# A Strassen-tiled decoder block: the last three output pairs as plain products in three token spans, and raw quarters of the merged tiles in a buffer of their own

**Profile.** One profiled execution on the slowest core, in us unless ns is written; L12 is line 12 of the kernel. 1 busy time (PEld: TensorE's weight loads), 2 busy tenths in 40 slices (PEclk: granted clock), 3 DMA queues, 4 the chain that ended last, 5 costly groups with the idle time before them and its releaser, 6 DMA issues.

```text
span 2959.6 us, 39315 instructions; the slowest of 8 cores (2953.3 to 2959.6 us)
## 1 busy us (share of the span) xinstructions
PE 2796.4 (94%) x14250; PEld 1281.0 (43%) x14250; DVE 1771.8 (60%) x2356; ACT 483.3 (16%) x707; POOL 332.9 (11%) x632
## 2 busy tenths in 40 slices
PE   0999999999999999999999999999999999999980
PEld 0444444444444444444444444444444443444430
DVE  7854555544564556644544443434789999855556
ACT  4501111111111110111111111111211111211110
POOL 0001111011101111111111100011111111000000
PEclk9999999999999999999999999999999999999995
DMA  9558789797878778898999977757977789788859
GB/s 272 110 93 143 121 123 138 118 143 122 133 122 153 121 124 128 116 142 126 128 166 161 165 132 132 131 123 210 290 222 216 212 235 294 178 174 174 174 137 347
DMA packets 153498, 484.50 MB, mean 164 GB/s; under 512 B 13536, under 2 KB 62048, under 8 KB 136416
## 3 DMA queue, kind: packets, MB, share of 16 engines
q0 software_dynamic: 79168, 283.16, 59.9%
q1 hardware_dynamic: 74144, 198.83, 21.0%
HBM read 628.08 MB, written 136.97 MB: 258 GB/s over the span
## 4 chain that ended last, share of the span: by engine, by line
PE 92%; DVE 3%; DMA 2%; SPq 1%; issue 1%; ACT 0%; DVEq 0%; ACTq 0%
PE ps L376 88%; PE ps L402 2%; DMA BIG<-x 1%; PE ps L467 1%; DVE BIG L637 1%; DVE BIG L1037 1%; SPq L1055 1%; DMA BIG<-gate_hold 1%; PE ps L371 0%; DVE SV L637 0%; SPq L1089 0%; DVE STG L1030 0%; DVE WR L637 0%; DVE SV L971 0%; DVE WR L640 0%
## 5 line engine op out<-in xcount | busy, mean ns | idle before, releaser
L376 PE MATMUL ps<-BIG,WR 128*128 128x512 bf16 x12320 | 2703.4, 379 | 10.7 <-DVE WR L640 7.2
L376 PEld LDWEIGHTS ps<-BIG,WR 128*128 128x128 bf16 x12320 | 1199.3, 98 | 1469.0 <-issue 18.5
L637 DVE TENSOR_TENSOR WR<-WR 128x2048 bf16<-128x2048 bf16 (+1 forms) x396 | 403.3, 1041 | 38.0 <-PE ps L371 38.0
L637 DVE TENSOR_TENSOR BIG<-ps,SV 128x512 f32<-128x512 f32 x292 | 194.6, 687 | 336.6 <-PE ps L376 324.9
L1208 POOL DMA_DIRECT2D WR<-win x300 | 159.0, 532 | 1701.9 <-PE ps L376 1609.7
L640 DVE TENSOR_TENSOR WR<-WR 128x2048 bf16<-128x2048 bf16 (+1 forms) x264 | 274.2, 1039 | 0.0
L371 PE MATMUL ps<-hh,WR 128*128 128x16 bf16 x1536 | 262.1, 171 | 0.0
L605 ACT ACTIVATE SV<-ps 128x512 f32<-128x512 f32 x132 | 78.8, 597 | 1102.8 <-PE ps L376 985.6
L727 DVE TENSOR_TENSOR SV<-SV,ps 128x512 f32<-128x512 f32 x132 | 90.5, 686 | 265.7 <-ACT SV L629 265.5
L637 DVE TENSOR_TENSOR SV<-ps,SV 128x512 f32<-128x512 f32 x216 | 143.8, 687 | 85.6 <-PE ps L376 79.5
L735 DVE TENSOR_TENSOR SV<-SV,ps 128x512 f32<-128x512 f32 x132 | 90.4, 685 | 170.5 <-PE ps L376 170.5
(11 more groups left out here) (84 smaller groups left out, 803.3 us busy)
## 6 DMA issues: line engine op xcount, KB each, us to landing
WR<-win POOLq DMA_DIRECT2D x300, 512.0 KB, 7.1
wbr_half<-wbr POOLq DMA_DIRECT2D x64, 512.0 KB, 12.7
WR<-wbr_half POOLq DMA_DIRECT2D x128, 256.0 KB, 7.4
BIG<-x SPq DMA_DIRECT2D x27, 1024.0 KB, 16.3
gate_hold<-BIG SPq DMA_DIRECT2D x27, 1024.0 KB, 5.8
WR<-wo POOLq DMA_DIRECT2D x52, 512.0 KB, 11.2
BIG<-gate_hold SPq DMA_DIRECT2D x17, 1024.0 KB, 12.1
ys_hold<-STG SPq DMA_DIRECT2D x16, 896.0 KB, 11.9
```

Source lines behind the costliest of these rows:

```text
L376: ins = t.matmul(bank(g, name)[:, 0:TH], w[:, k * 128:(k + 1) * 128], operand(g, m, k), start=fresh and k == 0, stop=k == K - 1, skip_grou ...
L637: return v.tensor_tensor(out=out, in0=in0, in1=in1, op=ALU.add)
```

**Starting point.**

| what | value |
|---|---|
| time, median of 3 runs (lowest) | 2967.25 us (2964.54) |
| the profiled execution | 2961.16 us |
| its span, slowest core | 2959.6 us |
| TensorE busy | 2796.4 us (94%) |
| VectorE busy | 1771.8 us (60%) |
| DMA, mean over the span | 164 GB/s |

**Reference program.**

```python
def rmsnorm(x, w):
    xf = x.astype(jnp.float32)
    y = xf * lax.rsqrt(jnp.mean(xf * xf, axis=-1, keepdims=True) + NORM_EPS)
    return (y * w.astype(jnp.float32)).astype(x.dtype)

...
def reference(x, norm_w, w_in, pool_w, pool_scale, conv_w, conv_b, gate_b, w_branch, w_out, final_norm_w):
    b, s, d = x.shape
    for l in range(DEPTH):
        h = rmsnorm(x, norm_w[l])
        proj = jnp.einsum('bsd,de->bse', h, w_in[l])
        u_p, z_p, u_c, b_c, c_c, z_c, g_logit = jnp.split(proj, SPLIT_POINTS, axis=-1)
        y_pool = causal_multiscale_pool(u_p, pool_w[l], pool_scale[l]) * jax.nn.silu(z_p)
        y_conv = causal_gated_shortconv(u_c, b_c, c_c, conv_w[l], conv_b[l]) * jax.nn.silu(z_c)
        ys = jnp.stack([y_pool, y_conv], axis=2)
        br = jnp.einsum('bsnc,ncd->bsnd', ys, w_branch[l])
        gates = jax.nn.sigmoid(g_logit.reshape(b, s, N_BRANCHES, d) + gate_b[l])
        merged = jnp.sum(gates * br, axis=2)
        x = x + jnp.einsum('bsd,de->bse', merged, w_out[l])
    return rmsnorm(x, final_norm_w)
```

**Patch.**

- Pairs 13, 14 and 15 leave the seven-product scheme. Each is done as eight plain products of quarters, and all three first for tokens 0 to 511 (span 0), then for 512 to 767 (span 1), then for 768 to 1023 (span 2). After each span the squares are summed and the inverse root is made for these tokens; all 16 pairs are scaled and sent for a span while the next one is multiplied. Pairs 0 to 12 are read back span by span, into tiles of BIG that the products have left.
- The plain products need the raw quarters 12 and 21 of merged, which the scheme overwrote. They are now made in 2 KB (per partition) of PW and stored to `raw_hold`; the tiles M7 and M6 are written from there. Quarter 12 comes back into the place of M1 and quarter 21 into that of M5. The weights of the three pairs are staged to DRAM as bf16 ahead of time.
- The norm's weight is put on by ScalarE before a pair is stored; the last scaling is one multiplication.

```diff
-GROUPS += [("wl", _n) for _n in range(3)] + [("wh", _n) for _n in range(3)] + [("wo", _n) for _n in range(3, 16)]
+GROUPS += [("wl", _n) for _n in range(3)] + [("wh", _n) for _n in range(3)] + [("wo", _n) for _n in range(3, 13)]
 NG = len(GROUPS)
+SPANS = [(0, TH), (TH, TH + TH // 2), (TH + TH // 2, T)]
+LAST_PAIRS = (13, 14, 15)
+DIRECT_SEM = (4, 5, 6, 7, 12, 13)
+ITEMS = 4 * 13
...
+        def back_pair(n, f):
+            if f == 0:
+                if n < 8:
+                    return CELLS[:, 2 * n:2 * n + 2, M6 * HALF:(M6 + 2) * HALF]
+                return CELLS[:, 2 * (n - 8):2 * (n - 8) + 2, 0:2 * HALF]
+            if f == 1 and n < 8:
+                return CELLS[:, 2 * n:2 * n + 2, M7 * HALF:(M7 + 1) * HALF]
+            cell, at = (2 + n, 0) if f == 1 else (n, M6)
+            return CELLS[:, cell, at * HALF:(at + 2) * HALF].rearrange("q (c t) -> q c t", c=2)
+
+        def span_pair(n, f):
+            lo, hi = SPANS[f]
+            if n >= 13:
+                return XR[n % 3][:, 0:2 * T].rearrange("q (c t) -> q c t", c=2)[:, :, lo:hi]
+            return back_pair(n, f)
+
+        def held(dram, n, f):
+            lo, hi = SPANS[f]
+            return dram[n].rearrange("q (c t) -> q c t", c=2)[:, :, lo:hi]
+
+        FINAL_ORDER = [13, 14, 15] + list(range(13))
+        BATCHES = [[range(0, 4), range(4, 8), range(8, 13)], [range(0, 8), range(8, 13)],
+                   [range(0, 4), range(4, 8), range(8, 12), range(12, 13)]]
+        BACK_SEM = [[0, 1, 2], [3, 14], [8, 9, 10, 11]]
+
+        def back_batch(n, f):
+            i = [n in b for b in BATCHES[f]].index(True)
+            return BACK_SEM[f][i], len(BATCHES[f][i])
+
+        OTHER = 4 * (PLACE[NG - 2] // 2)
+        SAME = 4 * (PLACE[NG - 1] // 2)
+        DW = [{w: WR[:, (OTHER + RAW[w]) * WSLOT:(OTHER + RAW[w] + 1) * WSLOT] for w in RAW},
+              {"11": PW[:, 0:2048], "21": shared(0, 2048), "12": shared(1, 2048), "22": shared(2, 2048)},
+              {w: WR[:, (SAME + RAW[w]) * WSLOT:(SAME + RAW[w] + 1) * WSLOT] for w in RAW}]
+        DW_ORDER = ("11", "21", "12", "22")
+
+        def dir_bank(f, r, ch):
+            base = 4 * (NG % 2)
+            return ps[(base + 2 * r + ch) % 8]
+
+        def sum_bank(f):
+            return ps[(4 * (NG % 2) + 6) % 8 + f % 2]
+
+        FACCS = [STGf[:, 0:TH], STGf[:, TH:TH + HALF], STGf[:, TH + HALF:2 * TH]]
+        FMEAN = [SV[:, 0:TH], SV[:, 3 * TH:3 * TH + HALF], SV[:, 4 * TH + HALF:5 * TH]]
+        FROOT = [SV[:, TH:2 * TH], SV[:, 3 * TH + HALF:4 * TH], SV[:, 5 * TH:5 * TH + HALF]]
+        FRS = [SV[:, 2 * TH:3 * TH], SV[:, 4 * TH:4 * TH + HALF], SV[:, 5 * TH + HALF:6 * TH]]
+
+        RAW_QUARTERS = [PW[:, 0:TH], PW[:, TH:2 * TH]]
...
+                        t.wait_ge(m_raw, 60)
+                    if n == 0 and m == M1:
                         t.wait_ge(m_tiles, 15)
                     if DIRECT < 9:
...
-            t.wait_ge(facc_made, 16 * 4)
-            t.wait_ge(ones_set, 2)
-            t.wait_ge(c22_made, NG)
-            t.wait_ge(c11_made, NG)
-            for th in range(2):
-                ins = t.matmul(ps[th][:, 0:TH], ones, FACC[th], start=True, stop=True)
-            ins.then_inc(pe_fsum, 1)
+            def span_sum(f):
+                lo, hi = SPANS[f]
+                t.wait_ge(facc_made, ITEMS + 6 * (f + 1))
+                t.wait_ge(ones_set, 2)
+                if f < 2:
+                    t.wait_ge(c21_made, NG)
+                    t.wait_ge(c11_made, NG)
+                else:
+                    t.wait_ge(fmean_made, 1)
+                t.matmul(sum_bank(f)[:, 0:hi - lo], ones2, FACCS[f], start=True, stop=True).then_inc(pe_fsum, 1)
+
+            for f in range(3):
+                lo, hi = SPANS[f]
+                for r in range(3):
+                    for ch in range(2):
+                        if f == 0 and r < 2:
+                            t.wait_ge(c22_made, NG - 1)
+                        elif f == 0:
+                            t.wait_ge(c22_made if ch == 0 else d2_made, NG)
+                        else:
+                            t.wait_ge(xn_made, ITEMS + 6 * (f - 1) + 2 * r + ch + 1)
+                        for half in range(2):
+                            if f == 0 and half == 0:
+                                t.wait_ge(w_in[DIRECT_SEM[2 * r + ch]], 16 * (TURNS[DIRECT_SEM[2 * r + ch] // 4] + 2))
+                            if half == 1 and f == 0:
+                                t.wait_ge(a12_in, 16)
+                            if half == 0 and f == 1:
+                                t.wait_ge(a21_in, 16)
+                            w = DW[r][DW_ORDER[2 * ch + half]]
+                            at = (M3, M1)[half] if f == 0 else (M5, M4)[half]
+                            for k in range(16):
+                                ins = t.matmul(dir_bank(f, r, ch)[:, 0:hi - lo], w[:, k * 128:(k + 1) * 128],
+                                               tile(k, at)[:, lo % TH:lo % TH + hi - lo],
+                                               start=half == 0 and k == 0, stop=half == 1 and k == 15)
+                        ins.then_inc(pe_dir, 1)
+                        if (f, r, ch) == (1, 0, 0) or (f, r, ch) == (2, 0, 1):
+                            span_sum(f - 1)
+            span_sum(2)
...
+                    a.wait_ge(xn_squared, 4 * (n + 1))
+                    for ch in range(2):
+                        area = chunk(XR[n % 3], ch)
+                        a.activation(out=area, in_=area, func=AF.Copy, scale=pcol(PC_FNW + n + 16 * ch)).then_inc(
+                            xn_weighted, 1)
...
-            a.wait_ge(fmean_made, 2)
-            a.activation(out=FROOT, in_=FRS, func=AF.Sqrt).then_inc(frs_root, 1)
+            for f in range(3):
+                lo, hi = SPANS[f]
+                for r, n in enumerate(LAST_PAIRS):
+                    for ch in range(2):
+                        k = ITEMS + 6 * f + 2 * r + ch
+                        a.wait_ge(xn_made, k + 1)
+                        a.wait_ge(facc_made, k)
+                        a.activation(out=FSQ[:, 0:hi - lo], in_=span(XR[n % 3], f, ch),
+                                     func=AF.Square).then_inc(xn_squared, 1)
+                    a.wait_ge(xn_squared, ITEMS + 6 * f + 2 * r + 2)
+                    for ch in range(2):
+                        area = span(XR[n % 3], f, ch)
+                        a.activation(out=area, in_=area, func=AF.Copy, scale=pcol(PC_FNW + n + 16 * ch)).then_inc(
+                            xn_weighted, 1)
+                a.wait_ge(fmean_made, f + 1)
+                a.activation(out=FROOT[f], in_=FMEAN[f], func=AF.Sqrt).then_inc(frs_root, 1)
...
+                if j == 0:
+                    v.wait_ge(pe_mix, 32)
+                else:
+                    v.wait_ge(raw_out, 16 * j)
                 for th in range(2):
                     for ch in range(2):
-                        add(dst(RAW_TILE[th, ch]), place_quadrant(held, th, ch), place_quadrant(gate, th, ch)).then_inc(m_raw, 1)
+                        to = dst(RAW_TILE[th, ch]) if th == ch else RAW_QUARTERS[th]
+                        add(to, place_quadrant(partner, th, ch), place_quadrant(gate, th, ch)).then_inc(m_raw, 1)
                 v.wait_ge(m_raw, 4 * (j + 1))
-                tiles_of(dst, m_tiles)
+                a11, a12, a21, a22 = dst(M3), RAW_QUARTERS[0], RAW_QUARTERS[1], dst(M4)
+                add(dst(M1), a11, a22)
+                add(dst(M5), a11, a12)
+                sub(dst(M7), a12, a22)
+                sub(dst(M6), a21, a11)
+                add(dst(M2), a21, a22).then_inc(m_tiles, 1)
...
+            def span_add(f, r):
+                n = LAST_PAIRS[r]
+                lo, hi = SPANS[f]
+                v.wait_ge(xr_in[n % 3], 16 * (n // 3 + 1))
                 for ch in range(2):
-                    q = chunk(final_area(n), ch)
-                    v.scalar_tensor_tensor(out=q, in0=q, scalar=pcol(PC_FNW + n + 16 * ch), in1=FRS, op0=ALU.mult,
-                                           op1=ALU.mult).then_inc(fin_made, 1)
-
-        FINAL_ORDER = [13, 14, 15] + list(range(13))
-
-        def final_area(n):
-            if n >= 13:
-                return XR[n % 3]
-            if n < 2:
-                return WR[:, 4 * n * 1024:4 * (n + 1) * 1024].bitcast(F32)
-            return BIG[:, (n - 2) * 4 * TH:(n - 1) * 4 * TH]
-
+                    v.wait_ge(pe_dir, 6 * f + 2 * r + ch + 1)
+                    q = span(XR[n % 3], f, ch)
+                    add(q, q, dir_bank(f, r, ch)[:, 0:hi - lo]).then_inc(xn_made, 1)
+                for ch in range(2):
+                    k = ITEMS + 6 * f + 2 * r + ch
+                    v.wait_ge(xn_squared, k + 1)
+                    v.wait_ge(facc_made, k)
+                    add(FACCS[f], FACCS[f], FSQ[:, 0:hi - lo]).then_inc(facc_made, 1)
+
+            def span_mean(f):
+                lo, hi = SPANS[f]
+                v.wait_ge(pe_fsum, f + 1)
```

(167 more changed lines are left out.)

3 lines of the change are left out of this document (removed).

**Effect.** The edit saved 0.55% of the run time.

| | before | changed |
|---|---|---|
| time, ratio of the two with 95% interval | 1 | 0.9945 [0.9928, 0.9963] |
| median time | 2966.28 us | 2948.15 us |
| span of the profiled execution, slowest core | 2959.6 us | 2945.0 us |

In some executions the cores of one die show a lower granted clock and the time is longer (3144.67 us and more for the kernel before); all times, ratios and traces from here on are of the others. The ratio puts the gain at 16 us (0.0055 x 2966); 39 us were forecast. The plain product is L580, the seven-product line is L453 now (L376 before), and the profiled core is core 6.

The account below looks back on a forecast made before the run. TensorE was taken to bound until 2875 us, then an 84.6 us tail. With 10.4 us of products added, TensorE ends near 2885; about 30 us follow, DMA bound 2922; span end 2921, 39 us earlier; time 2928 us, 2911 to 2948.

Parts of the forecast that it names:

- the one on the raw quarters: Branch stage: raw quarters leave VectorE's operations in number and shape as they are; 256 KB of stores per tile should hide.
- The plain products: Last three pairs: 48 more products of 512 columns, 10.4 us added, if 256 columns take half; TensorE would end near 2885.
- the forecast mechanism: Tail: half the tokens are normed and sent while the other half is multiplied, leaving one quarter and the queue after the products.
- VectorE's chain with the last transfer: After the last product: two additions, squares, sum, reciprocal, some 27 scalings of about 0.6 us; about 30 us with last transfer.
- a later bound from the DMA engines: From the last pairs' start near 2802: 42.5 MB at 355 GB/s, 120 us, so 2922 if engines are never idle.
- Idle time of TensorE ahead of the second span: Last three pairs: a pair read back lands 19.4 us after issue, so some idle time before the second span is likely.
- The way named as the strongest to the other side: Many 1 KB pieces cut DMA rate to two thirds; raw tiles and residuals late, TensorE waits some 25 us twice, ends 2975.

**Why the prediction was wrong.**

The forecast set the end of the slowest core at 2921 us; it came at 2945.0. Of these 24 us, 20 lie ahead of the last three pairs, which started at 2822.3 us and not near 2802, 2 in their products and 2 in the tail.

**The main cause of the shortfall lies in the branch stage, and the step that failed was the one on the raw quarters.** The change makes quarters 12 and 21 of each merged tile in 2 KB of PW and stores them to DRAM, 256 KB for a tile. The prediction said that they leave VectorE's operations as they are in number and shape, and that these stores should hide. The first half is true. The second is not: there is one 2 KB place for the quarters, so VectorE may not make the next tile's before the last tile's are stored. The store goes out by SyncE's queue behind reloads of 0.5 to 1 MB each, and took 12.6 us (median) to land between 2400 and 2560 us, where a tile is made every 12.1 us. VectorE had no slack there: in the kernel before it was busy for 77.0 of the 80 us from 2400 to 2480. Its 13.9 us of standing still (three times, on the core that ended last) came out as 10.9 more us of waiting on TensorE. The raw quarters alone, added to the kernel before, made it 13 us slower (ratio 1.0044 [1.0027, 1.0061]); put in turn into places that were free, in the changed kernel, they let the last three pairs start 8.9 us earlier.

The Trainium skill, "DMA: Bandwidth & Descriptors", section "Anatomy of one DMA — SWDGE (gpsimd) path", says that a semaphore wait happens on the issuing sequencer ahead of dispatch, and that the DMA engines only work off their queues. The trace agrees for SyncE: between 2400 and 2560 us it stood at the wait ahead of this store four times, 53.5 us in all, until VectorE had made the quarters. The issuing itself took time there too: seven reloads of 512 KB took SyncE 25.86 us to issue, and the store behind them, whose data were ready at 2424.9 us, was issued at 2428.96.

**ScalarE's new work was not thought of at all.** The prediction counted no cost for putting the norm's weight on the pairs ahead of their store. Two multiplications, 2.2 us, stand ahead of the copy that TensorE waits for. In groups of 12 us TensorE waited 4.1 us for that copy, 0.9 before. With the multiplications moved behind the copy it waited 1.0 us. The time of that kernel was too unsteady to price it (2936 to 2957 us); done on top of the free places for the quarters it brought the start 4.6 us forward, which is an indication and no more, since the intervals of the times overlap.

**The granted clock added to the loss.** On the slowest core, 56 products behind a gap of 6.40 us took 14.18 us, where 56 take 12.25 at a granted clock of 1.00 (2.4 GHz), and 112 behind a gap of 3.57 us took 26.17. The clock was 0.87 from 2440 to 2480 us and 0.83 from 2500 to 2520, means of stretches partly at 1.2 GHz. The five pieces of TensorE's timeline from 2447 to 2620 us that stand behind a gap of 1.79 us or more hold 631 products and took 144.6 us; at the rate of the pieces of 12.25 us (0.216 us for a product and 0.15 for a piece) they take 137.1, about 7.5 us less. So the late start of the last three pairs on this core, 24 us later than before (2822.3 against 2798.1), is 14.1 us of more waiting, about 7.5 from the clock, and 2.3 us that were there ahead of the first gap (2441.1 us against 2438.8). Gaps of 1.6 to 1.9 us, which the kernel before has nearly alike, cost no clock. The Trainium skill, "TensorE: Matmul & The Clock Gate", section "Part 1: The HAM clock gate (the "warmup" mystery)", says that the gate goes by how busy the engine has lately been. The trace of this core agrees: 0.83 from 2500 to 2520 us, around a gap of 6.38 us, and 1.00 from 2520 to 2560, where products ran without a gap. Core 0 of the kernel with the weighing moved doesn't: its clock was 0.81 from 2560 to 2600 us, though its products had run without a gap since 2509.6.

**With both causes taken away most of the forecast gain was there.** With the raw quarters put in turn into places that were free, and the weighing moved behind the copy, the last pairs started at 2803.1 us (median of the cores; 2816.6 with the change, 2800.0 before), and the kernel took 2932.9 us, ratio 0.9906 [0.9889, 0.9923] to the kernel before: 28 us gained instead of 16, of 39 forecast. Its slowest core ended at 2931.2 us, 10 us later than the forecast 2921: 3 us in the start, 3 in the products and 4 in the tail. In this kernel VectorE waited up to 2.6 us for a gate to be read back into PW, which it doesn't in the changed one; whether the quarters' stores in the same queue cause that is not shown.

**The plain products were priced nearly right.** Forecast were 10.4 us more for 48 more products, with a product of 256 columns at half of one of 512. The last three pairs took 84.8 us instead of 72.4, 12 us more; of the rest, 1.4 us are the two sums over partitions that now stand between products.

**The tail came out by the forecast mechanism, with two errors in size that cancel.** Forecast were 36 us from the last product to the end, measured 38.0, against 84.3 before. The forecast had about 30 us for VectorE's chain with the last transfer, and a later bound from the DMA engines: 42.5 MB at 355 GB/s, 120 us from the first plain product on. (That bound gave 2922 us, and the end was set at 2921.) Both are borne out. VectorE's chain took 25.0 us behind the last product, and with nearly all of the reading back left out the tail was 31.0 us. With it the engines stayed busy to the end (shares of 0.88 to 1.08 in every 10 us from 2822 to 2942), and the last 13.0 us were transfers alone: their load is worth 7 us. From the first plain product to the end it was 122.7 us. But only 38.1 MB went through in that time, since some of the weights and quarter 12 had been issued before, and at 310 GB/s: that the two give 120 us nearly as well is luck. With the products starting anywhere from 2803 to 2817 us (medians of four kernels) the tail stayed at 38.0 to 38.4 us. This tells nothing against the engines, because what is read back and sent is issued behind the products.

**Idle time of TensorE ahead of the second span did not come.** The forecast took the 19.4 us of a pair of 1 MB in the kernel before; in the changed one pairs come back in pieces of 512 and 256 KB, which landed in 13.9 and 8.9 us (medians), and on the slowest core TensorE worked through from the first plain product to the last with nothing but the sums between. In the kernel with free places for the quarters and the weighing moved, one core waited 1.6 us for quarter 21.

The way named as the strongest to the other side, a DMA rate down to two thirds and TensorE waiting 25 us twice, did not come either: the contention hit a small store 400 us earlier.

**What to carry to other kernels.**

A buffer that is used once per tile and must be stored before it is used again is a loop: compare the time from "data ready" to "landed", in the very stretch where the queue is fullest, with the shortest distance between two uses, and not with the average. Ask also which queue issues the store, and what stands ahead of it there. When a change adds work for an engine with much idle time, look at what stands behind that work in program order: 2.2 us on an engine that was busy for a sixth of the time cost TensorE 3 us.

**What the runs showed of the hardware.**

A gap of 6.40 us on TensorE cost about 2 us more behind it, by the clock (56 products in 14.18 us instead of 12.25), one of 3.57 us nearly as much (112 in 26.17, where twice 12.25 is 24.5), while gaps of up to 1.86 us cost nothing (12.25 us).

In one execution of the kernel with the weighing moved, the granted clock of core 0 was 0.81 from 2560 to 2600 us, 0.92 from 2600 to 2640 and 1.00 from there on, though its products ran without a gap in all of it. 0.81 is neither of the two levels, 1.2 and 2.4 GHz. From 2509.6 us on, 1400 products took 321.3 us, where at 0.216 us each they take 302.4. Core 2 of the same die was at 1.00 at that time. The runs don't tell why.

SyncE took 0.37 us to issue most of the 256 KB stores and up to 4.70 us for one behind reloads. Seven reloads of 512 KB took it 25.86 us to issue, 3.7 us each, at a DMA share of 0.90.
